# A new order of the projection and retention step of a hybrid encoder layer: transpose banks two products apart, the cast one step later

**Profiler page.** How to read it: one execution, slowest core, us unless ns; L and a number is a source line. 1 busy time by engine, 2 the same in 40 slices (tenths; PEclk the granted TensorE clock), 3 DMA queues, 4 the chain that set the end, 5 groups by cost and what they waited for, 6 DMA issues and landing times.

```text
span 2197.0 us, 41832 instructions; the slowest of 8 cores (2175.5 to 2197.0 us)
## 1 busy us (share of the span) xinstructions
PE 1825.3 (83%) x13091; PEld 896.9 (41%) x13091; DVE 945.4 (43%) x1658; ACT 920.8 (42%) x1579; POOL 843.9 (38%) x1228
## 2 busy tenths in 40 slices
PE   0999999999838888885767777876885999999996
PEld 0545444444314444443224443332343554444443
DVE  0312343112324444443697656788654221542234
ACT  0321242111114444443697778898864111421111
POOL 2010154112435656575256344555653001540025
PEclk9999999999869999998886889899887999999998
DMA  9595556884768788882854921111137675344212
GB/s 171 96 143 92 100 135 134 144 150 96 183 136 196 181 185 195 177 157 95 193 115 96 183 59 62 49 47 45 62 81 208 106 120 106 102 124 77 48 39 96
DMA packets 215073, 262.91 MB, mean 120 GB/s; under 512 B 119871, under 2 KB 148292, under 8 KB 213582
## 3 DMA queue, kind: packets, MB, share of 16 engines
q0 software_dynamic: 54896, 112.75, 32.6%
q1 hardware_dynamic: 159966, 147.48, 22.3%
HBM read 302.65 MB, written 76.56 MB: 173 GB/s over the span
## 4 chain that ended last, share of the span: by engine, by line
PE 54%; issue 9%; POOL 9%; DVE 9%; DMA 7%; ACT 7%; SPq 2%; DVEq 0%; ACTq 0%; POOLq 0%
PE p_pA L660 15%; PE p_pB L666 14%; PE p_pY L712 7%; PE p_Gb L935 6%; DMA s_BIG<-w_condP 2%; DMA s_XR<-xin 2%; PE p_P L1712 2%; PE p_Yc L1660 2%; POOL s_XO L401 2%; ACT s_JA L1798 2%; POOL s_T L399 1%; ACT s_E L1805 1%; SPq L1642 1%; POOL s_BS L1979 1%; PE p_P L1716 1%
## 5 line engine op out<-in xcount | busy, mean ns | idle before, releaser
L561 DVE TENSOR_TENSOR s_H<-s_S,p_pB 128x512 bf16<-128x512 f32 (+1 forms) x220 | 133.3, 607 | 530.0 <-PE p_pB L666 519.7
L712 PE MATMUL p_pY<-s_WD,s_H 128*128 128x512 bf16 x1496 | 333.5, 384 | 15.6 <-DVE s_T L577 12.2
L494 ACT ACTIVATE s_S<-p_pA 128x512 f32<-128x512 f32 (+1 forms) x220 | 117.2, 534 | 520.8 <-PE p_pA L660 518.9
L712 PEld LDWEIGHTS p_pY<-s_WD,s_H 128*128 128x128 bf16 x1496 | 146.9, 99 | 194.6 <-issue 27.4
L1798 ACT ACTIVATE s_JA<-s_I,s_BS 128x2080 bf16<-128x2080 f32 (+14 forms) x142 | 200.1, 1409 | 50.1 <-POOL s_BS L1979 46.0
L1870 DVE TENSOR_SCALAR_CACHE_REDUCE s_JD<-s_I,s_BS 128x1664 bf16<-128x1664 f32 (+14 forms) x128 | 188.1, 1470 | 62.0 <-POOL s_BS L1979 57.9
L660 PE MATMUL p_pA<-s_BIG 128*128 128x512 bf16 (+1 forms) x880 | 185.6, 355 | 9.1 <-ACT s_S L494 3.6
L660 PE MATMUL p_pA<-s_xmT,s_RB 128*128 128x512 bf16 (+1 forms) x880 | 181.4, 349 | 5.0 <-ACT s_xmT L471 3.1
L666 PE MATMUL p_pB<-s_xmT,s_RB 128*128 128x512 bf16 (+1 forms) x880 | 180.3, 348 | 0.0
L666 PE MATMUL p_pB<-s_BIG 128*128 128x512 bf16 (+1 forms) x880 | 180.0, 347 | 0.0
L1805 ACT ACTIVATE s_E<-p_P 128x512 bf16<-128x512 f32 x306 | 165.0, 597 | 30.4 <-PE p_P L1716 22.4
(11 more groups left out here) (213 smaller groups left out, 2845.1 us busy)
## 6 DMA issues: line engine op xcount, KB each, us to landing
s_BIG<-f1gu POOLq DMA_DIRECT2D x44, 512.0 KB, 7.7
s_RB<-f2gu POOLq DMA_DIRECT2D x44, 512.0 KB, 6.2
s_BIG<-w_condP POOLq DMA_DIRECT2D x36, 512.0 KB, 9.7
ct_scratch<-s_PO SPq DMA_DIRECT2D x40, 256.0 KB, 3.8
s_XR<-xin SPq DMA_DIRECT2D x17, 512.0 KB, 8.2
n_scratch<-s_NB SPq DMA_DIRECT2D x34, 256.0 KB, 2.2
xs_scratch<-s_XO SPq DMA_DIRECT2D x17, 512.0 KB, 3.1
s_TAB<-k_rtab SPq DMA_DIRECT2D x17, 512.0 KB, 6.9
```

The lines of the kernel that those rows point to most:

```text
L494: e.activation(out=S[m % 2][:, 0:sn], in_=pA[m % 2][:, 0:sn], func=AF.Silu).then_inc(*hit(s + "_s", m))
L561: e.tensor_tensor(out=H[:, st[2], s0:s0 + sn], in0=S[m % 2][:, 0:sn], in1=pB[m % 2][:, 0:sn], op=ALU.mult).then_inc(*hit(s + "_h", m))
L712: ins = e.matmul(pY[half][:, :], lhsT=H[:, f, l0:l0 + 128], rhs=WD[:, f, half * 512:(half + 1) * 512], start=(f == 0), stop=(f == NFC - 1))
```

**Starting point.**

| What | Value |
|---|---|
| time, median of 3 runs | 2202.05 us (2200.07 to 2208.24) |
| the profiled execution: its own time; span of its slowest core | 2198.36 us; 2197.0 us |
| busy over the span | PE 83%, DVE 43%, ACT 42%, POOL 38% |
| 800 to 840 us, a stretch of stage two | PE 33.85 us, DVE 18.20, ACT 19.08, POOL 24.37; granted clock 1.00; DMA share 0.81, 185 GB/s |
| one step of stage two, from one `sc` to the next | 861 to 883 us |
| first and last start of a product of stage two | 637.8 and 1020.0 us |
| PE's waits for the copies of cache pieces, 520 to 1100 us | 3.7 us for ACT (4 times), 2.6 us for DVE (4 times) |
| one copy out of a transpose bank | ACT 1.01 us, DVE 0.69 us; the input's first modulation 1.23 us |

**Reference program.**

```python
h = modulate(x, sh2, sc2)                      # x * (1 + scale) + shift, per sequence
z = jnp.einsum('btd,de->bte', h, w_in)         # 1024 -> 4168 columns
rq, rk, rv, rg, aq, ak, av, iq, ik, iw = jnp.split(z, split_points, axis=-1)
rq = apply_rope(rq.reshape(B, T, RET_HEADS, RET_DK), rcos, rsin)
rk = apply_rope(rk.reshape(B, T, RET_HEADS, RET_DK), rcos, rsin) * (RET_DK ** -0.5)
...

def retention_chunk(S, q, k, v):               # 4 heads of 128
    scores = jnp.einsum('bnhd,bmhd->bhnm', qf, kf) * D[None]
    inner = jnp.einsum('bhnm,bmhe->bnhe', scores, vf)
    cross = jnp.einsum('bnhd,bhde->bnhe', qf, S) * decay_q
    S_new = jnp.exp(lg * C)[None, :, None, None] * S + jnp.einsum('bmhd,mh,bmhe->bhde', kf, decay_k, vf)
    return S_new, inner + cross

o_ret = head_norm(o_ret) * jax.nn.silu(rg)
```

**Change tried.** The list of a step gets a new order. `p` entries now name their bank: most go to TX, and in odd steps one goes to TQ (before, all went to TX). The cast of a tile's projections, which ScalarE did right after g8 of its own step, becomes an entry of its own behind g0 of the next step. `op` moves from behind g0 to behind g1, `at` 0 from behind g1 to behind g3, `at` 1 from behind g2 to behind g6, and `or` from behind g4 to behind g8. The first step does no cache piece. The bank TX counts as free after the first of the two modulation instructions (`b_xf`), not after the second (`b_xm`). The instructions themselves stay.

```diff
--- before.py
+++ after.py
@@ -723,38 +723,39 @@
 
 def second_order():
 
-    left = [("p", u) for u in range(40)]
+    left = list(range(40))
     o = [("x", 0)]
 
-    def prep():
+    def prep(bank):
         if left:
-            o.append(left.pop(0))
+            o.append(("p", left.pop(0), bank))
 
     for t in range(NT):
         o.append(("g", t, 0))
         if t:
-            o.append(("op", t - 1))
+            o.append(("cast", t - 1))
         o.append(("g", t, 1))
         if t:
+            o.append(("op", t - 1))
+            prep("TX")
+        o.append(("g", t, 2))
+        if t % 2:
+            prep("TQ")
+        o.append(("g", t, 3))
+        if t:
             o.append(("at", t - 1, 0))
-        o.append(("g", t, 2))
-        if t:
-            o.append(("at", t - 1, 1))
-        o.append(("g", t, 3))
-        prep()
-        o.append(("g", t, 4))
-        if t:
-            o.append(("or", t - 1))
-        o += [("rt", t), ("g", t, 5)]
+        o += [("g", t, 4), ("rt", t), ("g", t, 5)]
         if t + 1 < NT:
             o.append(("x", t + 1))
         o += [("g", t, 6), ("sc", t)]
-        prep()
-        o.append(("g", t, 7))
-        if t % 2:
-            prep()
-        o.append(("g", t, 8))
-    o += [("op", NT - 1), ("at", NT - 1, 0), ("at", NT - 1, 1), ("or", NT - 1)]
+        if t:
+            o.append(("at", t - 1, 1))
+        o += [("g", t, 7), ("g", t, 8)]
+        if t:
+            o.append(("or", t - 1))
+            prep("TX")
+    t = NT - 1
+    o += [("op", t), ("cast", t), ("at", t, 0), ("at", t, 1), ("or", t)]
     assert not left
     return o
 
@@ -920,7 +921,7 @@
                     for q in range(8):
                         ins = e.transpose(TX[:, q, :], NBI[t % 2][:, q * 128:(q + 1) * 128], c.identb[:])
                     ins.then_inc(*hit("b_xt", t))
-                    free["TX"] = ("b_xm", t)
+                    free["TX"] = ("b_xf", t)
                 elif k == "g":
                     t, g = st[1:]
                     m = gno[st[1:]]
@@ -1005,13 +1006,15 @@
                     ins.then_inc(*hit("b_ot", t))
                     free["TQ"] = ("b_or", t)
                 elif k == "p":
-                    u = st[1]
-                    e.wait_ge(*at(*free["TX"]))
+                    u, bn = st[1:]
+                    bank = TX if bn == "TX" else TQ
+                    if free[bn]:
+                        e.wait_ge(*at(*free[bn]))
                     e.wait_ge(*at("sw_pk%d" % (u % 3), u))
                     for q in range(8):
-                        ins = e.transpose(TX[:, q, :], PK[u % 3][:, q, :], c.identb[:])
+                        ins = e.transpose(bank[:, q, :], PK[u % 3][:, q, :], c.identb[:])
                     ins.then_inc(*hit("b_pt", u))
-                    free["TX"] = ("b_pv" if u % 2 else "b_pa", u)
+                    free[bn] = ("b_pv" if u % 2 else "b_pa", u)
 
         def act(e):
             for st in order:
@@ -1046,8 +1049,8 @@
                             e.wait_ge(*at("b_vt%d" % (t % 2), t - 2))
                         e.copy(out=ZV[t % 2][:], in_=src[:]).then_inc(*hit("b_ev"))
                         e.copy(out=ZVb[t % 2][:], in_=src[:]).then_inc(*hit("b_e", (t, g)))
-                    if g == 8:
-                        cast(e, t)
+                elif k == "cast":
+                    cast(e, st[1])
                 elif k == "rt":
                     t = st[1]
                     e.wait_ge(*at("b_rt", t))
@@ -1075,7 +1078,7 @@
                     e.wait_ge(*at("b_pt", u))
                     if u >= 2:
                         e.wait_ge(*at("b_ps%d" % (u % 2), u - 2))
-                    e.copy(out=PO[u % 2][:], in_=TX[:]).then_inc(*hit("b_pa", u))
+                    e.copy(out=PO[u % 2][:], in_=(TX if st[2] == "TX" else TQ)[:]).then_inc(*hit("b_pa", u))
 
         def cast(e, t):
             e.wait_ge(*at("b_ar", t))
@@ -1093,7 +1096,7 @@
                         e.wait_ge(*own("b_xm"))
                     if t >= 2:
                         e.wait_ge(*at("b_g", (t - 2, 8)))
-                    e.tensor_tensor(out=by_sequence(XF[:], t), in0=by_sequence(TX[:], t), in1=columns(XG[:], t), op=ALU.mult).then_inc(*hit("b_xf"))
+                    e.tensor_tensor(out=by_sequence(XF[:], t), in0=by_sequence(TX[:], t), in1=columns(XG[:], t), op=ALU.mult).then_inc(*hit("b_xf", t))
                     e.wait_ge(*own("b_xf"))
                     e.tensor_tensor(out=by_sequence(XM[t % 2][:], t), in0=by_sequence(XF[:], t), in1=columns(XH[:], t),
                                     op=ALU.add).then_inc(*hit("b_xm", t))
@@ -1159,7 +1162,7 @@
                     e.wait_ge(*at("b_pt", u))
                     if u >= 2:
                         e.wait_ge(*at("b_ps%d" % (u % 2), u - 2))
-                    e.tensor_copy(out=PO[u % 2][:], in_=TX[:]).then_inc(*hit("b_pv", u))
+                    e.tensor_copy(out=PO[u % 2][:], in_=(TX if st[2] == "TX" else TQ)[:]).then_inc(*hit("b_pv", u))
 
         def pload(e, u):
             if u >= 3:
```

**Effect.** The edit saved 1.2% of the run time.

The changed kernel takes 0.9875 of the time before (95% interval 0.9852 to 0.9897), 27.5 us less of 2202; its four runs lie between 2166.66 and 2180.5 us. The profiled execution took 2166.66 us, the fastest of them, with a span of 2165.3 us on its slowest core, core 7, beside 2197.0 us before. TensorE was busy for 1822.3 us of it, 84% beside 83%. Ratios and intervals here use only the runs in which neither group of four cores fell to a lower granted clock, two to four runs of each changed kernel; the times of a stage and its waits are from one profiled execution of each.

The account below looks back on a forecast made before the run. TensorE was taken to set the pace in the second stage, its own waits being what is left. Up to 57 us of waits removed, 14 us added: net -43 us, about 2159 us, range 2143 to 2182 us.

Parts of the forecast that it names:

- The old waits, 57 us in TensorE's stream: Second stage: TensorE's waits for bank evictions, modulation, cast and piece copies (21.7, 17.9, 10.9, 6.3 us) go, up to 57 us.
- the cast would be off the path: Second stage: the cast is issued a product later, so the projection transposes' 10.9 us wait for it goes.
- A new wait behind VectorE, 10 to 16 us in 8 steps: Steps with odd first cache piece: VectorE copies it after the retention block, so TensorE waits 1.3 to 2 us each.
- The forecast's own times, 9.7 less 8.0 to 8.5: In those steps the bank is free some 9.7 us after step begin; TensorE wants it at 8.0 to 8.5.
- Transfers as a second brake: Second stage: transfer share, already 0.81, rises to about 0.95 with steps one sixth shorter; loads or stores may come late.
- The way to the other side: Transfers saturate, steps keep their length, the longer VectorE chain adds 14 us: about 2216 us; chance of slower 0.04.

**Why the prediction was right, and where it missed.**

The forecast was 2159 us, 43 us less, with a range of 2143 to 2182 us: 57 us of TensorE's waits gone, 14 us of a new one. Measured were 27.5 us by the timed runs, inside the range; the direction and the mechanism held, and the forecast gain was 1.6 times the measured one.

**The main cause of the gain** is that the transposes no longer wait for an earlier use of their PSUM bank. TensorE's instructions are the same ones, and its idle time in the projection and retention stage fell: the stage went from 393.8 to 360.4 us, its listed waits from 67.9 to 37.8 us (means of 8 cores). Two parts done alone show it. The kernel before with nothing but the retention output's transposes moved behind the last product ran in 0.9918 of the time (stage 15.5 us shorter); with nothing but the bank of the inputs taken as free after the first modulation it ran in 0.9913 (18.4 us shorter). The two together would make 33.9 us, as much as the whole change gave the stage: what the moved cast, the moved projection transposes and the moved cache pieces saved and what they cost came out about even. A kernel with these two parts and no other was not run, so whether it is as fast as the whole change is open. The page "Perfetto Trace Analysis" of the Trainium skill (Optimizing Tensor Performance, Matmuls) says that independent groups of matmuls should rotate through PSUM banks so that the eviction of one overlaps the products of the next. By that rule the trace agrees: before, the transposes of q and k followed those of the retention output in one bank, with no product between, and waited up to 1.5 us in all 16 steps; with about two products between, these waits are gone. The mean step took 20.5 us where it took 22.2 before (one core each), and a step without any wait 17.9.

**The old waits, 57 us in TensorE's stream, go and were on the path: right for nearly all.** The sum of listed waits fell by 30.1 us and the stage by 33.4. Of the 57 us only 2.3 us stay, at the last tile, where no next step hides the cast. That the cast would be off the path was right, but it needed only the moved transposes and not the moved cast: with the cast put back where it was, TensorE's wait for it was still the 2.3 us of the last tile, and the stage took 359.5 us beside 360.4.

**A new wait behind VectorE, 10 to 16 us in 8 steps: right in place and cause, a little small.** It measured 16.4 us in 8 waits. VectorE copied an odd piece only after the whole retention block, and the next transposes into that bank waited. In one such step the bank came free 10.2 us after the step's start, where the forecast had 9.7, and TensorE wanted it at 8.6; the wait was 1.78 us. The forecast's own times, 9.7 less 8.0 to 8.5, give 1.2 to 1.7 us a step, slightly under the 1.3 to 2 us that it wrote; the longest wait measured on the slowest core was 3.01 us.

**Transfers as a second brake: right as a warning, and missing from the sum.** This is the step that failed. The sum had no term for transfers, and two came:
- Stores of the transposed pieces landed late for two buffers (a copy waited 5.92 us for one), and the transposes of q and k, which now share a bank with a cache piece in odd steps, waited 6.3 us for the copies (means of 8 cores). With four buffers these waits were gone and the stage 5.0 us shorter.
- In the first step the weights of its last two products come by transfers that end some 32 us after the stage's start. Before, TensorE waited 6.7 us for a cache piece in that time. The new order has no piece there, TensorE reaches those products sooner and waits 9.6 us for their weights: 3.0 us more. From the start of the stage to the scores of the second step the two profiled cores took 50.4 us before and 49.9 us after, so the waits removed there bought next to nothing.

Added up: 14 us forecast for new waits became 16.4 + 6.3 + 3.0 us, and 2.3 us of the old stayed: 28.0 us, 14 above the forecast, which brings 43 down to 29. The listed waits fell by 30.1, as 2.1 us of waits for VectorE's rotation, which the forecast did not count, went as well. The timed runs have 27.5, the stage itself 33.4, and what makes up the difference was not found; the runs of the changed kernel spread over 14 us, and the attention stage alone over 9 us from core to core.

**The new wait behind VectorE could not be won back by itself**, though it stands in the forecast's sum as an item of its own. With VectorE's copy put first, its 16.4 us were gone and the stage still took 360.1 us, as the waits for late stores grew from 4.0 to 14.4 us. With four buffers as well it took 342.6 us (ratio 0.9784). With VectorE's wait gone the stores landed later, 6.2 to 7.5 us after issue beside 5.1 to 5.8; that the slower pace had let them keep up is the likely reading, and no run separates it from the order of the copies.

**The way to the other side** (transfers saturate, each step keeps its length, 2216 us) did not come about. From 680 to 960 us the share of transfers rose from 0.81 to 0.84 on the 8 cores to 0.90 to 0.92, near the 0.95 that was forecast, and the steps got shorter all the same. The forecast had reached 0.95 by steps a sixth shorter, which goes with 57 us saved and not with its net of 43; they got 8% shorter. The share was 0.97 to 1.02 in the kernel that also had VectorE's copy first and four buffers, and there loads of pieces were waited for, 6.9 us on the mean of the cores.

What stays open: how much of the 342.6 us stage is the transfers' rate and how much TensorE's own work, 97% busy there, was not separated.

**What to carry to other kernels.**

List, for each shared bank, who writes it, who empties it, and what that engine does just before in its own program order: the distance in time counts from when the emptying engine gets to the copy, not from how long the copy takes. Where a stage gets shorter, put a price on every transfer whose buffer is reused within a step or two; two buffers that no engine was seen to wait for at 22 us a step were short at 20.5. Before a change of several parts is kept whole, run its parts: here two of them, each alone, sum to all that it gained in its stage. When two waits stand in front of the same instruction, or one behind the other, taking one away may show nothing: remove both before judging either.

**What the runs showed of the hardware.**

- A gap of TensorE costs more than its length. After 5.87 us without work its granted clock was 0.50 (1.2 GHz) for about 4 us, and the product then took 3.62 us in place of 1.89 us. In the steps of the kernel before and of the changed one, single waits of 1.3 to 2.23 us between stretches of full work left it at 1.00, on the two cores looked at. A wait of 3.01 us in the changed kernel did not: the clock was 0.57 in the 3 us after it and the next product took 3.58 us. At the last tile, where there was little work before and after, waits of 2.26 and 2.29 us were followed by 0.50 to 0.52. In the changed kernel the waits of 4.75 and 5.85 us for weights had the same effect: the product after them took 3.57 us at 0.50.
- Stores of 256 KB landed later as the transfers' share came near 1. Median time from issue to landing over the 8 cores, 680 to 960 us: 4.2 to 5.3 us before, at a share of 0.81 to 0.84; 5.3 to 6.4 us in the changed kernel, at 0.90 to 0.92; 4.8 to 7.4 us with four buffers, at 0.94 to 0.98; 8.6 to 10.0 us with four buffers and VectorE's copy first, at 0.97 to 1.02. The share alone does not give the time: at 0.97 and 0.98 cores of the last two kernels had 8.6 and 7.4 us, and most cores with four buffers were no slower than with two. The page "DMA: Bandwidth & Descriptors" of the Trainium skill (Queues, rings and completion order) says that each DMA engine serves its queues in turn, a packet at a time. These rows do not contradict it, and show no single packets: SyncE's stores and GpSimd's loads of pieces slowed down together (256 KB loads from 5.9 us before, on core 0, to 6.9 and 10.6 us on the slowest cores), although SyncE issued no more stores per step.
